# Summing two tokens' expert output over partitions: accumulating transfers in SBUF in place of a matmul with ones

## What was changed

For 14 of the 15 experts that use `acc_left`, `fold_left` on TensorE is gone. GpSimd starts seven transfers instead, one after another, each of which adds the upper half of the partitions of `acc_left` that still count to the lower half (64, 32, ... 1 rows of 8 KB), and an eighth that moves the second token's sum to partition 1. They stand between the list's chunks of the next expert: two ahead of the first chunk and one after each of the first six. Then GpSimd scales the two rows into `y_left` and adds them to `h_acc` with an indirect accumulating transfer. VectorE's first step of the next expert into `acc_left` waits for that scaling (`left_scaled`). In the first turn of the loop the transfers run on zeros, and the fold of the fifteenth expert stays on TensorE, after the loop. A chunk of the list may start one quarter earlier than before. The small operations that spread indices and gates over partitions for the old form run once, not in each turn. The last expert's gate and up products take their 258 columns in the plain form (3 x 258 columns, not 260 + 256 + 258), so that ScalarE and VectorE no longer treat its two left-over tokens apart there.

```diff
+            def carry(n):
+                pool.wait_ge(carrier_set, CARRIES * n + 1 + carried[0])
+                carried[0] += 1
+                carry_wait()
+
+            def tree_step(n, i):
+                pool.wait_ge(left_done, 32 * n)
+                pool.wait_ge(tree_summed, 16 * (TREE + 1) * n + 16 * i)
+                if i < TREE:
+                    w = P >> (i + 1)
+                    carry(n)
+                    pool.dma_start(acc_left[0:w], acc_left[w:2 * w], accum_op=ALU.add).then_inc(tree_summed, 16)
+                else:
+                    carry(n)
+                    pool.dma_start(acc_left[1:2, 0, :], acc_left[0:1, 1, :]).then_inc(tree_summed, 16)
+
+            def scatter_left(n):
+                pool.wait_ge(tree_summed, 16 * (TREE + 1) * (n + 1))
+                pool.wait_ge(left_scaled, n + 1)
+                nc.gpsimd.tensor_tensor(y_left[0:LEFT], acc_left[0:LEFT, 0, :],
+                                        gates_now[0:LEFT, 2:3].broadcast_to([LEFT, D]), ALU.mult)\
+                  .then_inc(left_scaled, 1)
...
+                pool.indirect_dma_start(h_acc, bass.IndirectOffsetOnAxis(ap=idx_now[0:LEFT, 2:3], axis=0),
+                                        y_left[0:LEFT, :], None, bounds_check=T - 1, oob_is_err=False,
+                                        compute_op=ALU.add).then_inc(left_scattered, 16)
...
+                tree_step(n, 0)
+                tree_step(n, 1)
                 for c in range(NT):
-                    pool.wait_ge(quarters, QE * n + c + 10)
-                    pool.wait_ge(carrier_set, CARRIES * n + 1 + c)
-                    carry_wait()
+                    pool.wait_ge(quarters, QE * n + c + 9)
+                    carry(n)
                     pool.indirect_dma_start(list_rows, ...).then_inc(list_sent, 16)
+                    if c + 2 <= TREE:
+                        tree_step(n, c + 2)
+                    elif c + 2 == TREE + 1:
+                        scatter_left(n)
...
                 if k == 0:
-                    dve.wait_ge(folded, n)
+                    dve.wait_ge(left_scaled, n + 2)
                     nc.vector.tensor_scalar(acc_left[:, t], down_row_view(k), by, None, ALU.mult)\
...
                 gate_up(n + 1, 0)
-                fold_left(n)
+            fold_left(NE - 2)
...
-                    products_x(bank[:, q % 4, :], q % 4).then_inc(quarters, 1)
+                    if with_finals:
+                        products(bank[:, q % 4, 0:CAP], q % 4, x_hi, x_lo, True, True).then_inc(quarters, 1)
+                    else:
+                        products_x(bank[:, q % 4, :], q % 4).then_inc(quarters, 1)
```

More of the change, by code:

```diff
@@ L293, in encoder_kernel @@
         raw_more = sb("raw_more", [P, SLOTS - LAST_SLOTS, 8 * 256], f32, all_but_last)
+        y_left = sb("y_left", [P, D], f32, all_but_last)
         all_but_last.close()
@@ L462, in encoder_kernel @@
         left_done = sem("left_done")
+        left_ready = sem("left_ready")
+        tree_summed = sem("tree_summed")
+        left_scaled = sem("left_scaled")
+        left_scattered = sem("left_scattered")
         folded = sem("folded")
@@ L497, in encoder_kernel @@
                       (slice(768, 896), (4, 5, 6)), (slice(896, D), (7, 0, 1)))
-        CARRIES = NT + 5
+        TREE = 7
+        CARRIES = NT + TREE + 5
         LEFT_STEPS = {20: 0, 21: 1, 22: 2, 23: 3, 24: 4, 25: 5, 26: 6, 28: 7, 29: 8, 30: 9,
@@ L713, in _ @@
                     src = rest[:]
+            carried = [0]
+            def carry(n):
[18 more added lines that the diff above has]
+                  .then_inc(left_scaled, 1)
+                pool.wait_ge(left_scaled, n + 2)
+                pool.wait_ge(scattered, 32 * n)
+                carry(n)
+                pool.indirect_dma_start(h_acc, bass.IndirectOffsetOnAxis(ap=idx_now[0:LEFT, 2:3], axis=0),
+                                        y_left[0:LEFT, :], None, bounds_check=T - 1, oob_is_err=False,
+                                        compute_op=ALU.add).then_inc(left_scattered, 16)
             def send_list(n):
@@ L730, in send_list @@
                         .then_inc(list_sent, 16)
+                    if c + 2 <= TREE:
+                        tree_step(n, c + 2)
+                    elif c + 2 == TREE + 1:
+                        scatter_left(n)
                 pool.wait_ge(list_sent, 16 * NT * n + 16 * NT)
-                pool.wait_ge(carrier_set, CARRIES * n + 1 + NT)
-                carry_wait()
+                carry(n)
                 with nc.allow_non_contiguous_dma(reason="a list of pairs"):
@@ L746, in _ @@
             gather(first=True)
+            pool.wait_ge(part_routed, NT)
+            nc.gpsimd.memset(acc_left[:], 0.0).then_inc(left_ready, 1)
+            nc.gpsimd.memset(idx_now[:], 3 * T).then_inc(left_ready, 1)
+            nc.gpsimd.memset(gates_now[:], 0.0).then_inc(left_ready, 1)
+            pool.wait_ge(left_ready, 3)
+            nc.gpsimd.memset(y_left[:], 0.0).then_inc(left_scaled, 1)
             pool.wait_ge(slotted, 1)
@@ L751, in _ @@
                 pool.wait_ge(list_ready, 3 * n + 6)
-                pool.wait_ge(carrier_set, CARRIES * n + 2 + NT)
                 pool.wait_ge(x_turned, XT * n + XT)
-                carry_wait()
+                carry(n)
                 gather()
                 pool.wait_ge(list_kept, 3 * n + 3)
[L757 to L769, removed]
+                pool.wait_ge(scattered, 32 * n)
+                pool.wait_ge(left_scattered, 16 * n + 16)
                 pool.wait_ge(y_rows_done, 4 * n + 4)
-                pool.wait_ge(carrier_set, CARRIES * n + 4 + NT)
-                carry_wait()
+                carry(n)
                 for b in range(2):
@@ L775, in _ @@
                                             y_rows[:, b, :], None, compute_op=ALU.add).then_inc(scattered, 16)
[L776 to L784, removed]
+            assert carried[0] == CARRIES
+            carried[0] = 0
+            pool.wait_ge(carrier_set, CARRIES * (NE - 1) + 1)
+            for j in range(2 * LEFT):
+                at = slice(QUAD * j, QUAD * j + LEFT)
+                pool.wait_ge(quad_set, 3 + 2 * j)
+                nc.gpsimd.tensor_tensor(idx_quad[at, :], idx_small[0:LEFT, :], quad_i[0:LEFT, j:j + 1], ALU.add)\
+                  .then_inc(quad_set, 1)
+                pool.wait_ge(quad_set, 4 + 2 * j)
+                nc.gpsimd.tensor_tensor(gate_quad[at, :], gates_now[0:LEFT, 2:3], ones[0:LEFT, 0:1], ALU.mult)\
+                  .then_inc(quad_set, 1)
+            pool.wait_ge(quad_set, 4 * LEFT + 3)
+            pool.wait_ge(quad_done, 1)
+            carry(NE - 1)
+            pool.indirect_dma_start(h_halves, bass.IndirectOffsetOnAxis(ap=idx_quad[:, 0:1], axis=0),
+                                    y_quad[:], None, bounds_check=2 * T - 1, oob_is_err=False,
+                                    compute_op=ALU.add).then_inc(left_scattered, 16)
+            pool.wait_ge(scattered, 32 * (NE - 1))
+            pool.wait_ge(left_scattered, 16 * NE)
             pool.wait_ge(x_turned, XT * NE)
@@ L994, in rows_out @@
             def rows_out(n):
-                act.wait_ge(scattered, 48 * n)
+                act.wait_ge(scattered, 32 * n)
                 act.wait_ge(list_kept, 3 * n + 3)
@@ L1012, in gate_up @@
                         act.wait_ge(hid_done, KF * n + 4 * b)
[L1013 to L1018, removed]
+                        if with_finals:
+                            nc.scalar.activation(silu[:, fc], bank[:, q % 4, 0:CAP], ACT.Silu)\
+                              .then_inc(silu_done, 1)
+                        else:
+                            nc.scalar.activation(silu[:, fc, 0:256], bank[:, q % 4, 0:256], ACT.Silu)\
+                              .then_inc(silu_main, 1)
+                            act.wait_ge(left_gate_done, KF * n + 4 * b + fc + 1)
+                            act.wait_ge(silu_main, KF * n + 4 * b + fc + 1)
+                            nc.scalar.activation(silu[:, fc, 256:CAP], left_gate[:, fc], ACT.Silu)\
+                              .then_inc(silu_done, 1)
                     else:
@@ L1075, in _ @@
                 gate_up(n + 1, 0, rows_of=n)
-                act.wait_ge(folded, n + 1)
-                act.wait_ge(quad_set, 4 * LEFT * (n + 1) + 3)
-                nc.scalar.activation(y_quad[:], bank[:, 4, :], ACT.Copy, scale=gate_quad[:, 0:1]).then_inc(quad_done, 1)
+            act.wait_ge(folded, 1)
+            act.wait_ge(quad_set, 4 * LEFT + 3)
+            nc.scalar.activation(y_quad[:], bank[:, 4, :], ACT.Copy, scale=gate_quad[:, 0:1]).then_inc(quad_done, 1)
             for b in range(1, 4):
@@ L1419, in gate_up @@
                     fc = 2 * (q // 4) + q % 2
-                    if q % 4 >= 2:
+                    if q % 4 >= 2 and with_finals:
+                        dve.wait_ge(quarters, QE * n + 8 * b + q + 1)
+                        dve.wait_ge(silu_done, KF * n + 4 * b + fc + 1)
```

(17 more changed lines are left out.)

## The computation

```python
cap = CAPACITY_FACTOR * T // N_EXPERTS          # 2 * 2064 // 16 = 258
g, idx = lax.top_k(jnp.swapaxes(aff, 1, 2), cap)
xs = ...                                        # the chosen rows, (experts, cap, 1024)
hid = jax.nn.silu(jnp.einsum('becd,edf->becf', xs, w_gate)) * \
    jnp.einsum('becd,edf->becf', xs, w_up)      # f = 2048
ys = jnp.einsum('becf,efd->becd', hid, w_down) * g[..., None]
out = zeros.at[idx].add(ys)                     # rows are added back to their tokens
```

## Where the time went without the edit

| | before |
|---|---|
| time, median of 3 (lowest to highest) | 2454.59 us (2454.47 to 2455.62) |
| the profiled execution's own time, and its span | 2456.06 us, 2454.2 us |
| TensorE busy | 2375.6 us (97%) |
| VectorE, ScalarE, GpSimd busy | 80%, 51%, 38% |
| mean granted clock of TensorE | 0.985 of full speed |
| DMA, mean | 198 GB/s |

### Its profile

The page is one execution under the profiler, slowest core; times in us unless marked ns, Lnnn a source line. Parts: engine busy times, 40 slices in busy tenths (PEclk is TensorE's granted clock), DMA queues, the critical chain, the costliest instruction groups (busy, mean ns, idle before and its releaser), DMA issues.

```text
span 2454.2 us, 50203 instructions
## 1 busy us (share of the span) xinstructions
PE 2375.6 (97%) x17338; PEld 2215.9 (90%) x17338; DVE 1960.6 (80%) x3027; ACT 1248.7 (51%) x2210; POOL 921.1 (38%) x1013
## 2 busy tenths in 40 slices
PE   7958999999999999999999999999999999999987
PEld 7947989898999989898999989898999989899986
DVE  5666797979788797979788797979788797979765
ACT  5754545454545545454545545454544545454554
POOL 0001526344361526344361535344361535345111
PEclk9968999999999999999999999999999999999998
DMA  7764648485765748485765749485665748585684
GB/s 238 213 195 135 186 131 258 150 255 171 222 200 160 224 135 258 152 251 177 213 200 160 231 137 257 154 242 186 204 206 152 233 145 256 155 241 177 209 286 167
DMA packets 345812, 486.12 MB, mean 198 GB/s; under 512 B 23117, under 2 KB 294997, under 8 KB 345778
## 3 DMA queue, kind: packets, MB, share of 16 engines
q1 hardware_dynamic: 318370, 433.82, 56.8%
q0 software_dynamic: 23232, 36.67, 6.9%
q10 hardware_dynamic: 4176, 15.21, 1.7%
HBM read 443.27 MB, written 46.31 MB: 199 GB/s over the span
## 4 chain that ended last, share of the span: by engine, by line
PE 87%; issue 3%; DVE 1%; POOL 1%; ACT 1%; DMA 0%; DVEq 0%; POOLq 0%; ACTq 0%
PE bank L1536 85%; PE bank L1541 1%; ACT marks_a L925 0%; POOL fin L800 0%; DMA x_rows<-u_rows,idx 0%; DVE w_lo L1364 0%; POOL h_rows L808 0%; DVE h_rows L1497 0%; POOL fin L796 0%; POOL out L829 0%; DVE x_lo L1369 0%; DVE key_t L1245 0%; DVE y_rows L1488 0%; DVE marks_v L1219 0%; DVE flag L1226 0%
## 5 line engine op out<-in xcount | busy, mean ns | idle before, releaser
L1536 PE MATMUL bank<-x_lo,w_hi 128*128 128x260 f32 x4096 | 1163.8, 284 | 5.6 <-DVE w_lo L1364 4.3
L1536 PE MATMUL bank<-x_hi,w_lo 128*128 128x258 f32 x4096 | 1151.0, 281 | 0.0
L1536 PE MATMUL bank<-x_hi,w_hi 128*128 128x256 f32 x4096 | 1144.9, 280 | 0.0
L1364 DVE TENSOR_TENSOR w_lo<-raw,w_hi 128x1024 fp32r<-128x1024 f32 x584 | 714.8, 1224 | 105.6 <-ACT w_hi L947 100.5
L1536 PEld LDWEIGHTS bank<-x_lo,w_hi 128*128 128x128 f32 x4096 | 772.6, 189 | 20.8 <-issue 14.6
L1536 PEld LDWEIGHTS bank<-x_hi,w_hi 128*128 128x128 f32 x4096 | 779.0, 190 | 0.6
L1536 PEld LDWEIGHTS bank<-x_hi,w_lo 128*128 128x128 f32 x4096 | 769.0, 188 | 0.0
L947 ACT ACTIVATE w_hi<-raw 128x1024 fp32r<-128x1024 f32 x581 | 609.5, 1051 | 296.4 <-PE bank L1536 282.6
L683 POOL TENSOR_TENSOR carrier<-carrier 128x1 f32<-128x1 f32 x360 | 160.7, 446 | 1069.1 <-ACT y_rows L1001 427.0
L728 POOL DMA_INDIRECT list_rows<-pair_now,slot_now x285 | 418.4, 1468 | 107.5 <-issue 106.4
L1390 DVE SCALAR_TENSOR_TENSOR acc_left<-raw,hid_left,acc_left 128x1024 f32<-128x1024 f32 x330 | 421.7, 1278 | 0.0
(11 more groups left out here) (214 smaller groups left out, 2149.9 us busy)
## 6 DMA issues: line engine op xcount, KB each, us to landing
raw<-in_moe_w_down SPq DMA_DIRECT2D x98, 1024.0 KB, 5.0
raw<-in_moe_w_gate SPq DMA_DIRECT2D x97, 1024.0 KB
raw<-in_moe_w_up SPq DMA_DIRECT2D x97, 1024.0 KB, 8.6
raw_more<-in_moe_w_gate SPq DMA_DIRECT2D x31, 1024.0 KB
raw_more<-in_moe_w_up SPq DMA_DIRECT2D x31, 1024.0 KB, 7.4
raw_more<-in_moe_w_down SPq DMA_DIRECT2D x30, 1024.0 KB, 4.8
h_in<-in_x SPq DMA_DIRECT2D x18, 512.0 KB, 5.6
h_acc<-h_mid SPq DMA_DIRECT2D x17, 448.0 KB, 4.9
```

The lines of the kernel that those rows point to most:

```text
L1364: nc.vector.tensor_tensor(w_lo[:, a % 4], split_view(a, last), w_hi[:, a % 4].bitcast(f32), ALU.subtract).then_inc(split_lo, 1)
L1536: return nc.tensor.matmul(dst, lhs, rhs, start=start, stop=stop)
```

## Forecast, written ahead of the run

The prediction took TensorE to bound the kernel where the change acts. Fourteen folds of 1.2 us, up to 17 us, would leave its path and about 15 us stay saved, giving 2440 us, range 2436 to 2464.

## Timing with the edit

Run time went up by 7.2%.

| | before | after |
|---|---|---|
| time, median (lowest to highest) | 2454.53 us (2453.95 to 2455.62) | 2631.48 us (2627.18 to 2633.35) |
| the profiled execution's span | 2454.2 us | 2630.2 us |
| TensorE busy | 2375.6 us | 2410.6 us |
| TensorE not busy (span less busy) | 78.6 us | 219.6 us |
| mean granted clock of TensorE | 0.985 | 0.956 |

The change makes the kernel slower by 177 us: a ratio of 1.0719, 95% interval 1.0703 to 1.0735. Of the 176 us between the spans 141 are idle time of TensorE; 35 are more busy time, although fourteen folds of about 1.06 us busy are gone.

What follows compares the result with a forecast made beforehand.

Steps and rivals of the forecast that it cites:

- The fold's price: On TensorE inside an expert: one fold costs about 1.2 us of its matmul stream, up to 17 us for fourteen.
- The room for the transfers: Between VectorE's last sum (1058.0) and its next write of `acc_left` (1099.3): 41 us for eight transfers and scaling.
- eight transfers land in 30 us: GpSimd's chain: landings of 7 + 5 + 4 + 5 x 2.8 = 30 us, within 42 us including issue and scaling.
- GpSimd's own part: On GpSimd: some 1.2 us for each of the eight transfers, 10 us, besides their landing.
- A small overrun is hidden: On VectorE: it splits weights two to three quarters ahead, 5 us or more, which hides a small overrun of the transfers.
- GpSimd can catch up: On GpSimd: the list's chunks start later, but the delay can be made up over the twelve chunks left.
- The plain form gives TensorE nothing: Last expert: 774 columns of each triple move as before; only small work off the path is spared.
- The way to the other side: Transfers competing with weight loads land in 5 us; TensorE loses 70 us, near 2508 us; slower by over 0.2%: 0.23.

## Afterwards

### Why the prediction was wrong

It said 2440 us, in a range of 2436 to 2464; the kernel takes 2631.5 us, slower by 177. Point by point:

- **The fold's price held.** It was put at 1.2 us in TensorE's stream, 17 us for fourteen. With the transfers left out and all else of the change kept, the turn is 1.19 us shorter than before, 16.7 us in fourteen turns.
- **The room for the transfers held.** Some 41 us lie between VectorE's last sum and its next first step; 40 in the changed kernel.
- **The step that failed: eight transfers land in 30 us.** They were priced at 7 + 5 + 4 + 5 x 2.8 us from medians over the whole run, one of a full scatter and one of a tiny list read, which lies in a stretch with a DMA share of 0.51. They land in 9.2 + 6.8 + 6.6 + 6.5 + 6.2 + 5.5 + 3.2 + 1.6 = 45.6 us, so that transfers and scaling take 53 us, 13 more than there are. GpSimd's own part, put at 10 us for the eight, was about 5 (50.7 us from the first issue to the scaling, less 45.6), which by luck made up for a third of the miss. The main cause of the 177 us is this: eight transfers in a chain, most of which wait among the weight loads that fill the transfer engines in just this stretch. With the weight loads cut to a quarter of their bytes and the chain kept, the kernel took 2430.2 us; without the chain 2423.5 us; with plain moves in place of the adding ones still 2614.0 us; with no list chunk between two transfers, and the list later still, 2723.4 us and the same landings. The trace's records of single packets show the wait: the first packet of the 32 KB step starts 4.2 us after its issue beside the full loads, and 1.4 us beside a quarter of them. Not every part of the landing hangs on the loads: beside that quarter the eight landings still add up to 34 us in one turn, the 32 KB step to 4.4, and what holds them there stays open.

The profile of before already had a price from this stretch. Of its DMA issues, the scatter that adds the two tokens' sums to the output rows, a small accumulating transfer, though to DRAM, is issued 2 us after the fold (1063.20); last the median us to landing:
```profile
h_acc<-y_quad,idx_quad POOLq DMA_INDIRECT x15, 6.5
```
And four windows of 10 us from the fold to VectorE's next first step (columns: us, busy time and count of PE, PEld, DVE, ACT and POOL, granted clock, DMA share, GB/s) show how full the transfer engines are:
```profile
1059.00:1069.00 10.00, 10.00 (x84) 9.03 (x83) 6.13 (x11) 6.23 (x12) 3.21 (x6) 1.00 1.03 338
1069.00:1079.00 10.00, 10.00 (x87) 10.00 (x86) 6.75 (x13) 4.89 (x11) 6.26 (x8) 1.00 1.10 343
1079.00:1089.00 10.00, 10.00 (x87) 10.00 (x86) 5.89 (x14) 5.52 (x12) 6.95 (x8) 1.00 1.05 315
1089.00:1099.00 10.00, 10.00 (x86) 10.00 (x86) 6.63 (x13) 5.03 (x11) 5.95 (x8) 1.00 0.74 251
```
The DMA share (the time of all packets over the time of 16 transfer engines, which here passes 1) is 1.03 to 1.10 for 30 of the 40 us, at 315 to 343 GB/s; the mean over the run is 198 GB/s. The changed kernel shows the same in one turn, from inside a transfer of 16 KB, one of 8 KB and one of 4 KB:
```profile
1159.60:1165.30 5.70, 5.70 (x51) 5.70 (x50) 0.94 (x2) 1.93 (x4) 2.16 (x3) 1.00 1.02 405
...
1165.80:1169.20 3.40, 2.47 (x21) 2.27 (x20) 0.00 (x0) 0.00 (x0) 2.13 (x3) 1.00 0.23 77
...
1169.70:1171.70 2.00, 0.00 (x0) 0.00 (x0) 0.00 (x0) 0.00 (x0) 1.80 (x4) 1.00 0.01 2
```
At a share of 1.02 the 16 KB take 5.6 us; once VectorE and TensorE stand, SyncE, which issues the loads, waits up to 17.0 us for VectorE to free a buffer, the loads dry up, and 8 KB take 3.3 us and 4 KB 1.6. The stop is a part of why the last two steps are quick: with the transfers on a buffer of their own TensorE did not stand there, and 4 KB took 3.1 us at a share of 0.79, and 8 KB 3.5 us at 0.51.

The Trainium skill, "DMA: Bandwidth & Descriptors", section "Anatomy of one DMA — SWDGE (gpsimd) path", fits a transfer by about 2.0 us and its bytes at 436 GB/s, an estimate of 2.1 us for 32 KB. The 6.2 us measured here among the weight loads are three times that; the 1.6 us of the 4 KB move on idle transfer engines are a little below it. The Trainium skill, same title, section "Queues, rings and completion order", says that each transfer engine takes turns between its queues by packets; the 4.2 us ahead of a step's first packet fit that, but no run here tells waiting for a turn from any other delay ahead of the bytes.

- **"A small overrun is hidden" held; the overrun was not small.** VectorE waits 13 us for the sums in a turn, of which 5 to 6 are hidden; TensorE loses 108.2 us in fourteen turns.
- **"GpSimd can catch up" was wrong.** The list still comes late: VectorE waits 88.5 us for it and TensorE loses 44.5 us. With the transfers on a buffer of their own, so that VectorE need not wait for the sums, the late list alone holds the kernel at 2568.0 us, 144 above the 2423.5 us without transfers. The chain from VectorE's last sum through the transfers and the list to its reading is too long for the turn by itself.
- **The clock was left out.** TensorE's idle time grew by 141 us, its busy time by 35 where about 15 less were due. After a stop the stream is slow at first. Windows around the two stops of one turn, columns as above:
```profile
1171.00:1175.80 4.80, 0.00 (x0) 0.00 (x0) 2.20 (x4) 0.21 (x2) 3.23 (x3) 0.62 0.00 0
1175.80:1180.00 4.20, 4.15 (x23) 4.15 (x24) 4.07 (x9) 2.41 (x4) 2.92 (x3) 0.62 0.18 22
1180.00:1200.00 20.00, 20.00 (x171) 20.00 (x170) 19.29 (x32) 10.56 (x24) 18.46 (x20) 1.00 0.73 186
...
1216.00:1218.00 2.00, 2.00 (x7) 1.58 (x7) 1.97 (x3) 0.00 (x0) 1.40 (x3) 0.63 0.48 80
1218.00:1222.00 4.00, 4.00 (x14) 3.14 (x14) 4.00 (x4) 1.06 (x1) 0.71 (x1) 0.76 0.91 294
```
  At the first stop the granted clock is 0.62 on the mean while TensorE stands and in the 4 us in which it starts again, partly at the lower of its two levels (1.2 and 2.4 GHz), and 1.00 after. Behind the second stop, of 4.2 us, it is 0.63 and then 0.76. An estimate from these rows: 4.2 x 0.38 + 2 x 0.37 + 4 x 0.24 = 3.3 us lost in a turn, 46 us in fourteen, near the 50 that the busy time is over what was due.
- **"The plain form gives TensorE nothing" was wrong, to the other side.** The columns are the same, but in the last expert TensorE waited for VectorE: it was idle for 6.0 of 72 us of the gate and up stage. The plain form alone on the kernel before takes 2443.9 us, 11.3 less. With the 16.7 us of the folds that is 28 of the 30.5 us that the change gains without its transfers. The other 2.5 were not followed up; in the trace without transfers VectorE's first step in the loop is 2.3 us earlier.
- **The way to the other side was named, but too cheap.** Transfers of 5 us each were to give 2508 us. They land in 5.7 us on the mean; that sum let TensorE lose 5 us in a turn, where it lost 7.7 behind the sums and 3.2 more behind the list, and it had no clock in it.

### What to carry to other kernels

Price a transfer by the DMA share of the very stretch it will run in, not by its median over the run: here, at a DMA share of 1.0 to 1.1, a chain of dependent transfers paid 5.5 to 6.8 us a link from 16 to 256 KB. Best is the landing of a small transfer that already runs in that stretch, as the 6.5 us above. Where work is moved off the bounding engine, follow everything that stands behind it on the engine it moves to; here, with the wait for the sums taken away, the list behind the transfers still cost 144 of 208 us. And equal columns on TensorE do not make two forms equal: the last expert's plain form gave 11.3 us. Look at who feeds TensorE in that stage.

### What the runs showed of the hardware

- In SBUF, accumulating transfers of 256 KB down to 16 KB landed in 6.8 to 5.5 us beside weight loads at 302 to 405 GB/s. Beside a quarter of the load bytes 128 KB landed in 4.3 us at a DMA share of 0.50 and 32 KB in 4.4 at 0.29. 8 KB landed in 3.2 us where the loads had dried up. From 512 KB to 16 KB plain moves landed 0.3 to 0.7 us earlier.
- Of the 32 KB step the first packet started 4.2 us after the issue beside the full loads and 1.4 us beside the thin ones; its 8 KB packets lasted 0.63 and 1.28 us.
- A stop of TensorE of 7.6 us was followed by about 4 us at a mean granted clock of 0.62. With two stops in each of fourteen turns the mean was 0.956; without the transfers, and without the stops, it was 0.987 (profiled executions).
